# Bias line filled at first on VectorE instead of in turns on GpSimd, its load as one transfer, and two weight pieces issued ahead of it

### What is the reference?

```python
h = rmsnorm(x, norm_gain)
q_a, k_a, v_a, z_a, q_g, k_g, v_g, z_g, r_g = split(h @ w_in)
# attention: 8 heads of 64, 2 key heads, window 128, a sink per head
scores = q_a k_a^T / 8 + rel_bias[t5_bucket(distance)]     # -1e30 outside the window
p = exp(scores - m) / (sum exp(scores - m) + exp(sink - m))
attn = (p v_a) * silu(z_a)
# gated linear attention: 4 heads, keys 64, values 128
gk = log_sigmoid(r_g @ w_gate_up + b_gate) / 16
gla = rmsnorm(gla_chunked(q_g, k_g, v_g, gk)) * silu(z_g)
out = rmsnorm(x + concat(attn, gla) @ w_out)
```

### What was edited?

Three parts.

1. The line is filled on VectorE, at the very start. Sixteen of the 32 values (the near distances, one bucket each) are now one copy of 8 x 16; the other sixteen buckets stay fills of 2 to 15 elements, sixteen instructions. They wait for the constants (`const_loaded`). The line's memset is cut in two around the values. GpSimd's fills are gone, and its wait for the line with them.
2. The bias is loaded by one transfer of 128 x 8 x 256 instead of 8 of 128 x 256, and the second time by one of 128 x 8 x 128.
3. Two pieces of the group `G_ZA` are issued right behind `G_Q`, ahead of the waits for the line and the seventh state product and ahead of the bias; the other two follow the bias.

```diff
-    for j in range(P - 1, 2 * P - 1):
+    for j in range(P - 1 + NUM_BUCKETS // 2, 2 * P - 1):
...
-                        sp.wait_ge(line_set, 2 + len(runs))
+                        sp.wait_ge(line_set, 1)
                         sp.dma_start(line_dram.ap(), line[:]).then_inc(line_stored, 16)
                 for kt in range(0, KT, 2):
                     load_w(G_Q, kt)
+                load_w(G_ZA, 0)
+                load_w(G_ZA, 2)
                 sp.wait_ge(line_stored, 16)
                 prefix_done(sp)
-                def load_bias(h, first, loaded):
-                    sp.dma_start(bias[:, h, first:2 * P],
-                                 bass.AP(line_dram, h * 3 * P + first, [[1, P], [1, 2 * P - first]]))\
+                def load_bias(first, loaded):
+                    sp.dma_start(bias[:, :, first:2 * P],
+                                 bass.AP(line_dram, first, [[1, P], [3 * P, AH], [1, 2 * P - first]]))\
                       .then_inc(loaded, 16)
-                for h in range(AH):
-                    load_bias(h, 0, bias_loaded)
-                for kt in range(0, KT, 2):
-                    load_w(G_ZA, kt)
+                load_bias(0, bias_loaded)
+                load_w(G_ZA, 4)
+                load_w(G_ZA, 6)
...
-                for h in range(AH):
-                    load_bias(h, P, bias_again)
+                load_bias(P, bias_again)
...
-                    for a, b, k in runs[per_turn * q:per_turn * q + per_turn]:
-                        nc.gpsimd.tensor_scalar(line[:, a:b], zline[:, 0:b - a], rel_t[:, k:k + 1], None,
-                                                ALU.add).then_inc(line_set, 1)
...
-                nc.vector.memset(line[:], NEG).then_inc(line_set, 1)
-                nc.vector.memset(zline[:], 0.0).then_inc(line_set, 1)
+                def bias_line():
+                    near = P - 1 + NUM_BUCKETS // 2
+                    nc.vector.memset(zline[:], 0.0).then_inc(zline_set, 1)
+                    nc.vector.memset(line[:, 0:P - 1], NEG)
+                    nc.vector.memset(line[:, 2 * P - 1:3 * P], NEG)
+                    dve.wait_ge(const_loaded, 16)
+                    nc.vector.tensor_copy(line[:, P - 1:near], rel_t[:, 0:NUM_BUCKETS // 2])
+                    dve.wait_ge(zline_set, 1)
+                    for a, b, k in runs:
+                        last = nc.vector.tensor_scalar(line[:, a:b], zline[:, 0:b - a], rel_t[:, k:k + 1], None, ALU.add)
+                    last.then_inc(line_set, 1)
+                bias_line()
```

More of the change, by code:

```diff
@@ L263, in hybrid_block @@
         up_split = sem("up_split")
-        line_set = sem("line_set")
+        line_set, zline_set = sem("line_set"), sem("zline_set")
         line_stored = sem("line_stored")
@@ L577, in _ @@
                 rstd_step(1)
-                per_turn = -(-len(runs) // 4)
                 for q in range(PAIRS):
@@ L600, in _ @@
                         pool.wait_ge(const_loaded, 16)
-                        pool.wait_ge(line_set, 2)
                         nc.gpsimd.tensor_scalar(nsink[:], sink, -1.0, None, ALU.mult).then_inc(nsink_set, 1)
-                    for a, b, k in runs[per_turn * q:per_turn * q + per_turn]:
-                        nc.gpsimd.tensor_scalar(line[:, a:b], zline[:, 0:b - a], rel_t[:, k:k + 1], None,
-                                                ALU.add).then_inc(line_set, 1)
                 def mask_scores(t):
@@ L648, in gla_z @@
                     nc.gpsimd.tensor_tensor(o, o, z_s[:], ALU.mult).then_inc(gla_z_ready, 1)
-                pool.wait_ge(bias_loaded, 16 * AH)
+                pool.wait_ge(bias_loaded, 16)
                 nc.gpsimd.tensor_scalar(bias[:, :, P:2 * P], bias[:, :, P:2 * P], pen, None, ALU.add)\
@@ L1225, in bias_max @@
                         else:
-                            dve.wait_ge(bias_again, 16 * AH)
+                            dve.wait_ge(bias_again, 16)
                             for j in range(4):
```

### Where does the old version spend its time?

One profiled execution on the slowest core, in us unless ns is written; L12 is line 12 of the kernel. 1 busy time (PEld: TensorE's weight loads), 2 busy tenths in 40 slices (PEclk: granted clock), 3 DMA queues, 4 the chain that ended last, 5 costly groups with the idle time before them and its releaser, 6 DMA issues.

```text
span 256.7 us, 4948 instructions; the slowest of 8 cores (250.7 to 256.7 us)
## 1 busy us (share of the span) xinstructions
PE 224.7 (88%) x1424; PEld 197.3 (77%) x1424; DVE 171.3 (67%) x290; ACT 148.8 (58%) x297; POOL 81.3 (32%) x139
## 2 busy tenths in 40 slices
PE   4687947697979999999899999599999999999990
PEld 4576947696878988988698987488986786788890
DVE  0653557967689698996977660539998748656413
ACT  1755474569286584856564250664947985684311
POOL 3003368937929382634300002200002115250101
PEclk9799999999999999999999999799999999999996
DMA  5999993395984634243050538352663220466022
GB/s 136 231 326 255 245 366 117 84 136 196 187 268 146 193 120 157 82 128 123 1 166 0 163 77 249 91 157 86 122 172 118 86 79 11 159 166 242 0 82 82
DMA packets 13257, 37.24 MB, mean 145 GB/s; under 512 B 1576, under 2 KB 4528, under 8 KB 13104
## 3 DMA queue, kind: packets, MB, share of 16 engines
q1 hardware_dynamic: 13232, 36.94, 50.5%
HBM read 35.87 MB, written 1.06 MB: 144 GB/s over the span
## 4 chain that ended last, share of the span: by engine, by line
PE 47%; DMA 15%; POOL 12%; issue 9%; DVE 7%; ACT 4%; SPq 4%; POOLq 0%; ACTq 0%; DVEq 0%
PE acc L1532 23%; DMA x_raw<-x 8%; PE m_bank L1510 7%; POOL line L605 5%; DMA xt_raw<-xt 4%; DMA w_raw<-w_groups 3%; PE m_bank L1576 2%; POOL rstd L567 2%; PE m_bank L1559 2%; DVE x_s L1033 2%; PE m_bank L1646 2%; PE sfx L1665 1%; SPq L510 1%; PE m_bank L1626 1%; PE m_bank L1625 1%
## 5 line engine op out<-in xcount | busy, mean ns | idle before, releaser
L1532 PE MATMUL acc<-w_slot,xt_own 128*128 128x512 f32 x240 | 60.8, 405 | 3.2 <-ACT vb L930 3.2
L1532 PEld LDWEIGHTS acc<-w_slot,xt_own 128*128 128x128 f32 x240 | 45.0, 193 | 14.0 <-issue 4.4
L1510 PE MATMUL m_bank<-kw_s,x_s 128*128 128x256 f32 x336 | 43.9, 285 | 5.2 <-DVE kw_s L1104 5.2
L1510 PEld LDWEIGHTS m_bank<-kw_s,x_s 128*128 128x128 f32 x336 | 41.3, 191 | 6.7 <-issue 6.6
L428 DVE SCALAR_TENSOR_TENSOR w_slot<-w_raw,const,w_slot 128x512 fp32r<-128x512 f32 x48 | 34.9, 773 | 14.9 <-ACT w_slot L418 14.7
L418 ACT ACTIVATE w_slot<-w_raw,const 128x512 fp32r<-128x512 f32 x46 | 30.2, 721 | 19.7 <-DMA w_raw<-w_groups 19.6
L1456 PE MATMUL acc<-wkr,xt_s 128*128 128x272 f32 x240 | 33.1, 291 | 2.9 <-DVE xt_s L1013 2.5
L1456 PEld LDWEIGHTS acc<-wkr,xt_s 128*128 128x128 f32 x240 | 31.0, 188 | 4.1 <-issue 4.0
L702 ACT ACTIVATE junk<-x_raw 128x1024 bf16<-128x1024 f32 x16 | 16.8, 1051 | 7.6 <-DMA x_raw<-x 7.6
L564 POOL TENSOR_SCALAR ms<-ss 128x1 f32<-128x1 f32 x16 | 3.7, 228 | 52.4 <-ACT junk L702 52.0
L605 POOL TENSOR_SCALAR line<-zline,const 8x1 f32<-8x1 f32 (+11 forms) x32 | 20.0, 654 | 0.0
(11 more groups left out here) (201 smaller groups left out, 389.5 us busy)
## 6 DMA issues: line engine op xcount, KB each, us to landing
w_raw<-w_groups SPq DMA_DIRECT2D x28, 512.0 KB, 4.5
x_raw<-x SPq DMA_DIRECT2D x16, 512.0 KB, 5.6
xt_raw<-xt SPq DMA_DIRECT2D x14, 512.0 KB, 8.7
xt_raw<-xt SPq DMA_DIRECT2D x4, 256.0 KB, 7.2
bias<-bias_lines SPq DMA_DIRECT2D x8, 128.0 KB, 5.8
y<-x SPq DMA_DIRECT2D x1, 1024.0 KB, 7.8
out<-probs_t SPq DMA_DIRECT2D x2, 320.0 KB, 2.3
w_raw<-w_kr SPq DMA_DIRECT2D x2, 272.0 KB, 6.3
```

Source lines behind the costliest of these rows:

```text
L1510: last = nc.tensor.matmul(m_bank[kt // 2][:, kt % 2 * GKW:kt % 2 * GKW + GKW], x_s[:, s, a, kt * P:(kt + 1) * P], kw_s[:, w, s, :], start= ...
L1532: last = nc.tensor.matmul(acc[b][:, :], src, w_home(g)[:, w, kt, :], start=(kt == 0 and n == 0), stop=(kt == KT - 1 and n == 2))
```

### How long did it take before?

| what | us |
|---|---|
| median of 3 runs (259.7 to 261.6) | 259.79 |
| the profiled execution, its own time | 258.26 |
| its span on the slowest core (core 4) | 256.7 |
| spans of the eight cores | 250.7 to 256.7 |

### What happened to the run time?

Change in run time: -2.9%.

The changed kernel's median over its first four runs was 253.58 us (251.47 to 264.33) beside 260.06 for the kernel before; the ratio is 0.971, 95% interval 0.963 to 0.979. Without it the median is 253.16, and the ratio stands for 7.5 us less (5.4 to 9.5). Taken again beside the last experiments, the ratio was 0.972 (0.966 to 0.978), 7.2 us less than 258.4. The forecast was 253.0, a gain of 6.8. The profiled execution took 254.0 us, where the prediction had worked out 251.5 for it.

A forecast was written before the change was run, and what follows sets the result against it. Waits for GpSimd's factor in the turns and q1's wait for vb bound it. Core 4 gains 4.8 + 4.8, core 7 4.8 + 1.6; core 7 decides, a gain of 6.8: 259.8 - 6.8 = 253.0 us, range 250.0 to 256.5.

The forecast's parts named there:

- Part 1: Turns 1 to 4: without GpSimd's fills, waits for the factor go; 1.2 + 0.5 + 2.1 + 1.0 = 4.8 us, between 3.1 and 5.3.
- to product 0: First keys matmul on xt_s to first state product; turn 1's term, r_s no longer waits for the factor, 1.2 us.
- The fills at the start: VectorE's start: seventeen instructions of 0.27 us end at 7.9, ahead of the xt part at 8.97; cost 0.
- rival D: VectorE's start: fills as dear as on GpSimd delay the first matmul and all that follows; 264.3 us at 1.0 each; chance 0.04.
- break-even of 0.74 us a fill: VectorE's start: the cost per fill, over 17 instructions, at which the gain of 6.8 us is used up.
- Part 2: Bias loads: one transfer saves seven issues, about 3.3 us of SyncE's queue, but nobody on the path waits; worth 0.
- Part 3: After the turns: first G_ZA piece issued sooner, q1 follows q0 at once; 4.8 us on core 4, 1.6 on core 7.
- Rival A: Whole kernel: both gains in full, the deciding core having core 4's wait and slow clock; 250.2 us; chance 0.15.
- The third piece: G_ZA behind the bias transfer: lands at about 162.7, needed by 164.2; 1.5 us left, so cost 0.
- Rival C: After q1: third G_ZA piece late behind the big bias transfer, TensorE waits 1.7 us; 254.7 us; chance 0.07.
- Rival B: The turns: x transfers take over as the limit, only 1.2 + 1.6 us gained; 257.0 us; chance 0.09.
- Signs missed: Turns 1 to 4: r_s was to wait for rr at most 0.3 us, one of the signs given for each step.

The follow-up runs named there:

- e1: Kernel before with only the fills moved from GpSimd's turns to VectorE's start: 255.4 and 255.6 us beside 259.3, 3.8 less.
- e4: Kernel before with fills at VectorE's start and one bias transfer, all G_ZA pieces still behind it: ratio 0.983 (0.975 to 0.990), 4.5 us less.
- e3: Kernel before with only two G_ZA pieces moved ahead of the eight bias transfers: 255.3 us, ratio 0.985 (0.980 to 0.989), 3.9 us less.
- e5: Kernel before with fills at VectorE's start and two G_ZA pieces ahead of the bias, still eight transfers: ratio 0.971 (0.965 to 0.976).
- e8: Changed kernel with the bias, and the two waits in front of it, moved behind the third G_ZA piece: ratio 0.972 (0.968 to 0.977).
- e2: Kernel before with only the bias loads changed, one transfer in place of eight: 258.6 us, ratio 0.997 (0.992 to 1.001).
- e7: Changed kernel with 48 more fills behind the 16 at VectorE's start, into a tile nobody reads: ratio 0.974 (0.969 to 0.978).
- e6: Changed kernel with its 16 far fills at GpSimd's start instead of VectorE's: 250.43 us, ratio 0.968 (0.963 to 0.972).
- e12: Changed kernel with its 16 far fills back on GpSimd, eight ahead of turn 1's factor, eight ahead of turn 2's: 251.1 and 252.4 us beside 251.3.
- e9: Changed kernel with the load of up issued ahead of xt of tile 3: 251.08 us, ratio 0.972 (0.965 to 0.979).
- e10: The changed kernel measured once more, beside the last experiments: ratio 0.972 (0.966 to 0.978) to the kernel before.
- e11: Changed kernel with far fills at GpSimd's start, up issued sooner and the bias behind the third G_ZA piece: ratio 0.972 (0.965 to 0.978).

### Why was the prediction nearly right, step by step?

**What bounds the kernel.** It holds: the waits for the factor and the wait for vb were both on the path. Ending the first alone gives 3.8 us (e1; 4.5 in e4), the second alone 3.9 (e3).

**Part 1, 4.8 us forecast, 3.8 and 4.5 measured.** By stage, the means of the kernels without GpSimd's fills in the turns (changed, e1, e4, e5, e8) against those with them (before, e2, e3): to product 0, 22.17 against 23.32, 1.15 less (forecast 1.2); turn 2, 15.48 against 15.74, 0.3 less (0.5 forecast, within the spread of this stage); turn 3, 2.05 (2.1); turn 4, 0.9 (1.0). That is 4.4. The term of turn 3 is sure: all cores of these executions are within 0.2 us of their group's mean. But the prediction left out two losses: VectorE's split of xt_s comes 0.4 us later after its trigger, and turn 6 takes 14.8 and not 14.6 (both below, under what was not expected). With them the sum is 3.8, the same as e1's, but that is no proof. The keys of xt_s began 1.1 us later in the mean in the kernels without GpSimd's fills (26.8 against 25.65), of which the split explains 0.4; `up` landed 0.7 later there. Counted from the start of the span, product 0 began at 48.9 in the one group and 49.0 in the other. Whether the 0.7 goes with the change or is the chance of the first transfers, eight executions don't tell.

**The fills at the start, 0.** Right for what was reckoned: 0.14 us each in the place of the 0.27 taken, and the first matmul began at 9.6 us in the mean (9.9 before). The 0.4 and 0.2 us just named go with these fills, and the prediction had no term for them. But rival D's reckoning, "everything beyond delays the first matmul and all that follows", is wrong in its second half: e7 delayed the first matmul by over 4 us and the end, by the ratios, by 0.4 to 0.8. The cover was not only the 5.7 us before VectorE's own work but also the wait for up behind it. The break-even of 0.74 us a fill was therefore reckoned too low; how far the cover reaches beyond e7's 12 us was not tried.

**Part 2, 0.** Right (e2, and e5 against the changed kernel), and for the reason given: what is behind 1 MB lands about 11 us after the first issue of it (means of 10.8 to 11.4), in eight transfers or in one. The Trainium skill (DMA: Bandwidth & Descriptors, section Bandwidth) wants large transfers. Here the bias landed 9.0 and 9.4 us after its issue as one transfer (e2, e4, means over the cores) and 9.8 and 9.2 us after the first issue as eight (before, e1), which is hardly a difference, and the piece behind it was no sooner.

**Part 3.** Right in mechanism: no gap on any core. The step that failed is the size: 1.6 and 4.8 us were taken for the two kinds of core, and core 7, with the small one, was let decide (it ended 0.4 us before core 4 to begin with), so that only 6.8 - 4.8 = 2.0 was left for part 3. The mean over the cores of before is 3.6, and e3 shows 3.9 for the time of the whole kernel. One execution's slowest core was taken for the kernel's. Part 1's term, 4.8, lies above both of its measurements, though within their noise, and so the two errors went against each other: the forecast of 6.8 is close to the 7.5 and 7.2 measured partly by luck.

**Rival A**, both gains in full (9.6 us), was not reached: both intervals, 5.4 to 9.5 and 5.6 to 8.7, lie below it. Only the cores 0, 4 and 5 of before had the slow stretch behind the wait.

**The third piece, 0 with 1.5 us to spare.** The margin was not there on every core: the piece landed 9.7 to 14.4 us after the bias issue, where 12.0 was reckoned, and on core 0 TensorE waited 0.6. Rival C happens, at 0.8 us on two cores and 0.3 on a third, and 0.25 in the mean; not at its 1.7. The Trainium skill (DMA: Bandwidth & Descriptors, section Queues, rings and completion order) says that each DMA engine takes a ring's descriptors in order. e8 agrees: with the bias behind the third piece, no core has the loss. Being behind the bias is not enough for it, though; core 7's piece came 13.9 us after the bias issue, and its stretch has the usual 86.0.

**Rival B** did not come true as a whole, but its mechanism stopped core 2 in the profiled execution. In turn 4 ScalarE waited for x, r_t came late, and TensorE stood 1.11 us in the middle of the state product:

```profile
83.43 1.06 ACT L696 ACTIVATE junk<-x_raw 128x1024 bf16<-128x1024 f32 x1 [3.30 <-DMA x_raw<-x]
...
86.46 0.47 PE L1481 MATMUL g_bank<-up_s,r_t 128*128 128x256 f32 x2 [1.11 <-DVE r_t L1150]
```

That turn took 15.59 us there, where it took 14.23 to 14.26 on most cores. It is one reason why this execution took 254.0 and not 251.5. The same wait of over 3 us for x made turn 4 as long on core 4 of e4 and core 7 of e5 (15.65 and 15.51), and on no core before the change.

**Signs missed.** In turn 2 r_s still waited 0.55 us for the factor of the turn's first tile on four cores, where at most 0.3 was given, and 0.92 or more for that of the second tile on all eight, as in the kernel before. That second wait has no fill right in front of it.

### What carries over to other kernels?

Work without a due time, on an engine that others wait for inside a loop, can cost a turn the wait that it makes behind it (2.05 us in turn 3, nothing that can be shown in turn 2); it is free at the start, on either engine, as long as the transfers are still what everybody waits for. A small piece that is needed soon goes ahead of a large transfer that is needed late: what counted here was the bytes in front of it in the queue, not the number of issues. And a transfer at the head of a chain may only be the last of many; move it and see whether the next one takes its place.

### What did the runs show that was not expected?

**Where GpSimd's fills are dear.** The same sixteen fills took 5.2 to 5.9 us together in e6's start and 11.5 to 12.3 in e12's turns. On core 4 VectorE was busy for 1.8 of the 5.7 us of e6's fills; in the turns of before it was busy for 5.9 of 6.2 us beside the first eight fills. The Trainium skill (SBUF — State Buffer, section SBUF: two separate sides) says that GpSimd shares a pair of ports with VectorE, when VectorE is in a mode that uses both of its ports or has two inputs in SBUF, and that the one that holds the pair blocks the other for a whole instruction. The two sums agree with it; no run here separated the port from other causes.

**Two small losses that go with 16 fills on VectorE.** With them the split of xt_s began 0.93 us after its engine was free, and turn 6 took 14.8 us; without fills there (e6, e12, before), or with 64 (e7), it was 0.53 and 14.6. VectorE on core 5 of the changed kernel:

```profile
26.49 1.23 DVE L1019 TENSOR_TENSOR xt_s<-xt_raw,xt_s 128x1024 fp32r<-128x1024 f32 x1 [0.93 <-ACT xt_s L683]
```

VectorE on core 4 of e6:

```profile
23.95 1.22 DVE L1020 TENSOR_TENSOR xt_s<-xt_raw,xt_s 128x1024 fp32r<-128x1024 f32 x1 [0.53 <-ACT xt_s L688]
```

All kernels with exactly 16 fills on VectorE (changed, e1, e4, e5, e8, e9, e10) have 14.80 to 14.82 in turn 6, all others 14.59 to 14.61 (means over the cores). The three with no GpSimd fill in turn 3 and none on VectorE (e6, e11, e12) have 14.57 to 14.61 there, where those with 16 or 64 have 14.45 to 14.49. What lies behind it stays open; it was not tried further.

**A slow stretch does not follow every wait.** In the kernel before, q1 took 7.34 us after 3.21 idle on core 4 and as long after 2.89 on core 0, but on core 1 it took 5.73 after 3.10:

```profile
164.52 5.73 PE L1532 MATMUL acc<-w_slot,xt_own 128*128 128x512 f32 x24 [3.10 <-ACT vb L930]
```

In e1, core 5 took 5.71 after 2.83, and core 1 took 8.35 after 3.28, with a granted clock of 0.50, the lower level, from 160 to 162 (busy time by engine, clock, DMA share, GB/s):

```profile
160.00:162.00 2.00, 2.00 (x6) 1.54 (x5) 0.95 (x2) 0.62 (x2) 0.00 (x0) 0.50 0.62 234
```

So the price of such a gap is the gap alone on one core and nearly twice as much on another (3.28 + 2.6 us on e1's core 1), and the mean over the cores was the better estimate of what its end would give. What decides between the two stays open.
